# Hybrid attention and gated-MLP layer on eight cores: order of the first projections, of attention A's steps, and layout of weights in DRAM

### What is the reference?

```python
# one layer; the latent path ("group 1" in the kernel) runs first, then the context path ("group 0")
sh1, sc1, ga1, sh2, sc2, ga2 = split(silu(cond) @ w_mod + b_mod, 6)
h = rms_norm(x, g_attn_pre) * (1 + sc1) + sh1             # 1024 x 2048
qa, ka, va, qb, kb, vb = project(h, w_in)                 # 2048 x 4608: 8 + 8 + 8 + 8 + 2 + 2 heads of 128
oa = neighbourhood_attention(qa, ka, va, cache_a_k, cache_a_v, rpb)   # heads A: window of 8 x 16, learned bias
ob = attend(rope(norm(qb)), [cache_b_k, rope(norm(kb))], [cache_b_v, vb])   # heads B: grouped queries
x += ga1 * rms_norm(concat(oa, ob) @ w_out, g_attn_post)
h = rms_norm(x, g_ffn_pre) * (1 + sc2) + sh2
x += ga2 * rms_norm(conv_ffn(h, w_up, conv_w, conv_b, w_down), g_ffn_post)
# context path: the same without the window, the bias, rope and the cache
```

### What was edited?

Four things are changed together. (1) vA0 is computed like qA0 and kA0 on hS, without the shift, ahead of the shift blocks (`v1_mm`, `v1_out`); the shift's share, the same row for all tokens, is made by one more projection of the shift (`v_bias`) and added by GpSimd (`v_fix`). (2) The shift blocks come as half blocks by rows, eight loads of 1 MB into two halves of WX_AT, and are used between the projections' steps (`mod_half`). (3) Cached keys and values, the bias table and the taps are loaded earlier; attention A starts ahead of kvB. In attention A, `a_t` (transposes on TensorE, copy on ScalarE) stands ahead of `a_s`. (4) The host lays out the weights and the caches so that each partition's part of a block is one contiguous row; w_up is loaded with one transfer a block instead of two, the caches with one instead of two.

```diff
 def plan_weights(p):
-    first = [("c", 1, 0, s0), ("qA0", s1), ("c", 1, 1, s2), ("c", 1, 2, WX_AT), ("c", 1, 3, E_AT), ("kA0", s0), ("c", 0, 0, s2), ("c", 0, 1, WX_AT),
-             ("c", 0, 2, E_AT), ("c", 0, 3, s2), ("vA0", WX_AT), ("kvB", s2), (2, 0), (2, 1), ("qB0", s0), (2, 2), ("qB1", s2), (2, 3),
-             (3, 0), (3, 1), ("kA1", s0), (3, 2), (3, 3), ("vA1", s2), (4, 0), (4, 1), ("qA1", s0), (4, 2), (4, 3)]
+    first = [("c", 1, 0, s0), ("qA0", s1), ("c", 1, 1, s2), ("c", 1, 2, WX_AT), ("c", 1, 3, E_AT), ("kA0", s0), ("vA0", s2),
+             *(("h", jb, k, WX_AT + 8 * k) for jb in range(4) for k in range(2)),
+             ("kvB", WX_AT), ("qB0", s0), (2, 0), ("qB1", s2), (2, 1), (2, 2), (2, 3), (3, 0), ("kA1", s0), (3, 1), (3, 2), ("vA1", s2),
+             (3, 3), (4, 0), ("qA1", s0), (4, 1), (4, 2), (4, 3)]
...
-MODS = {"qA0": (), "kA0": (), "vA0": (), "kvB": ((2, 0), (2, 1), (2, 2)), "qB0": ((2, 3), (3, 0)), "qB1": ((3, 1), (3, 2)),
-        "kA1": ((3, 3), (4, 0)), "vA1": ((4, 1), (4, 2), (4, 3)), "qA1": ()}
+MODS = {"qA0": (), "kA0": (), "vA0": (), "kvB": ((2, 0), (2, 1)), "qB0": ((2, 2), (2, 3)), "qB1": ((3, 0), (3, 1)),
+        "kA1": ((3, 2), (3, 3), (4, 0)), "vA1": ((4, 1), (4, 2), (4, 3)), "qA1": ()}
...
 def plan_steps():
...
-    for i in range(8):
-        p.add("k1_mm", i, b, ...)
-        p.add("k1_out", i, b)
-        if i in (2, 5):
-            mod_col(0, i // 3, 6, 7)
-    mod_col(0, 2, 6, 7)
-    mod_col(0, 3, 6, 7)
+    halves = shift()                       # mod_half of half 0, then mod_half of half 1 and mod_col, for each of 4 blocks
+    for i in range(16):
+        b = i % 6
+        if i < 8:
+            p.add("k1_mm", i, b, ...)
+            p.add("k1_out", i, b)
+        else:
+            p.add("v1_mm", i - 8, b, ...)
+            p.add("v1_out", i - 8, b)
+        if i in (6, 8, 10, 12, 14):
+            next(halves)
+    for n in range(5, 8):
+        next(halves)
+        if n == 5:
+            p.add("bias_load", 0)
     p.add("shift_T")
     for k, nm in enumerate(("kA0", "qA0")):
         p.add("fix_mm", ...)
+    p.add("v_bias", 2, ...)
+    for k, nm in enumerate(("kA0", "qA0")):
+        p.add("fix_part", nm, k)
+        p.add("fix", nm, ...)
+    p.add("cv_load", 0)
+    p.add("v_fix")
...
+    p.add("ca", 0, 194, 5, ...)
+    p.add("bias_mask", 0)
     modulate(1, 0, 0, 512)
     modulate(1, 0, 512, 1024, "act")
...
     def attn_A(g, half, ready):
         for i in range(n + 4):
+            if 0 <= i - 3 < n:
+                p.add("a_t", key, j, ...)
             if i < n:
                 p.add("a_s", key, i, ...)
             if 0 <= i - 1 < n:
                 p.add("a_p", units[i - 1], i - 1)
-            if 0 <= i - 3 < n:
-                p.add("a_t", key, j, ...)
             if 0 <= i - 4:
                 p.add("a_o", key, j, ...)
...
         sA = Side(attn_A(g, 0, lambda h: True), 32 * 1.5 + 4 if g else 12.0)
+        while first and sA.t < 9.0:
+            sA.step()
...
         # tensor_engine
+            def v1_mm(t, b, u):
+                for c in range(16):
+                    m = e.matmul(out=bank(b), lhsT=hS[:, c, t * 128:(t + 1) * 128], rhs=W[:, c, :], start=c == 0, stop=c == 15)
+            def v_bias(b, u):              # shB: the shift's column broadcast to 128 columns
+                q.wait_ge(*to("shB", 0))
+                for c in range(16):
+                    m = e.matmul(out=bank(b), lhsT=shB[:, c, :], rhs=W[:, c, :], start=c == 0, stop=c == 15)
...
         # gpsimd_engine
-                if kind == "col":
-                    e.dma_start(out=W, in_=w_mod3[:, :, c0:c0 + 512])
-                elif kind == "in":
-                    e.dma_start(out=W, in_=w_in3[:, :, IN_COL[arg]:IN_COL[arg] + 512])
...
-                    for k, c0 in enumerate((i0 * 128, DFF + i0 * 128)):
-                        e.dma_start(out=W[:, :, 256 * k:256 * k + n * 128], in_=w_up3[:, :, c0:c0 + n * 128])
...
+                e.dma_start(out=mb(a, n), in_=w_flat[kind](arg))
+            def v_fix():
+                q.wait_ge(*to("vb_out", 0))
+                for t in range(NT):
+                    q.wait_ge(*(to("k_fix", 3) if t < 4 else to("q_fix", 3)))
+                    q.wait_ge(*(to("vf_a", t) if t % 2 else to("vf_d", t)))
+                    e.tensor_tensor(out=vA[:, 2 + t, :, :], in0=vf[t], in1=vbias, op=ALU.add)
...
 # host
+def _blocks(w, n):                         # w_in, w_out, the columns of w_mod: block, partition, row chunk, column
+    k, m = w.shape
+    return np.ascontiguousarray(w.reshape(k // 128, 128, m // n, n).transpose(2, 1, 0, 3).reshape(m // n, 128, k // 128 * n))
```

More of the change, by code:

```diff
@@ L216, in w_pump @@
                 return
-            under = [w[0] for w in self.w[max(0, i - 14):i] if w[4] < at + size and at < w[4] + w[3]]
+            under = [w[0] for w in self.w[max(0, i - 24):i] if w[4] < at + size and at < w[4] + w[3]]
             if any(n not in self.w_end for n in under):
@@ L259, in plan_weights @@
                     p.w_add("c%d_%d" % (e[1], e[2]), "col", (e[1], e[2]), 16, e[3])
+                elif e[0] == "h":
+                    p.w_add("h%d_%d" % (e[1], e[2]), "half", (e[1], e[2]), 8, e[3])
                 elif isinstance(e[0], str):
-                    p.w_add("in%d%s" % (g, e[0]), "in", e[0], 16, e[1], ("S",) if e[0] == "kvB" else ())
+                    p.w_add("in%d%s" % (g, e[0]), "in", e[0], 16, e[1])
                 else:
-                    p.w_add("m%d_%d" % e, "mod", e, 16, WX_AT if e == (2, 1) else s1)
+                    p.w_add("m%d_%d" % e, "mod", e, 16, s1)
             homes = (s2, s1, s0, WX_AT)
@@ L316, in mod_col @@
     def mod_col(v, jb, b, tb):
[L317 to L321, removed]
+        key = (v, jb)
+        ub = p.bank((b,), (("mc_part", key),))
+        ut = p.bank((tb,), (("mc_sum", key),))
+        p.ring["part"] = p.ring.get("part", 0) + 1
+        if v == 0:
+            p.add("mod_half", jb, 0, b, ub)
+            p.w_done("h%d_0" % jb, ("mh_full", (jb, 0)))
+            yield
+            p.add("mod_half", jb, 1, b, ())
+            p.w_done("h%d_1" % jb, ("mh_full", (jb, 1)))
+        p.add("mod_col", key, b, tb, ub, ut, p.ring["part"])
+        if v == 1:
+            p.w_done("c%d_%d" % key, ("mc_full", key))
+        yield
     q_use = {}
     for jb in range(4):
-        mod_col(1, jb, 6, 7)
+        next(mod_col(1, jb, 6, 7))
         p.add("scale_h", jb)
@@ L335, in plan_steps, with shift @@
         p.add("q1_out", i, i)
-    for i in range(8):
-        b = i % 6
-        p.add("k1_mm", i, b, p.bank((b,), (("kf_a" if i % 2 else "kf_d", i),)))
-        p.add("k1_out", i, b)
-        if i in (2, 5):
-            mod_col(0, i // 3, 6, 7)
-    mod_col(0, 2, 6, 7)
-    mod_col(0, 3, 6, 7)
+    p.add("taps", p.bank((7,), (("taps", 0),)))
+    p.add("ck_load", 0, 194)
+    def shift():
+        for jb in range(4):
+            yield from mod_col(0, jb, 6, 7)
+    halves = shift()
+    for i in range(16):
+        b = i % 6
+        if i < 8:
+            p.add("k1_mm", i, b, p.bank((b,), (("kf_a" if i % 2 else "kf_d", i),)))
+            p.add("k1_out", i, b)
+        else:
+            p.add("v1_mm", i - 8, b, p.bank((b,), (("vf_a" if i % 2 else "vf_d", i - 8),)))
+            p.add("v1_out", i - 8, b)
[5 more added lines that the diff above has]
+            p.add("bias_load", 0)
     p.add("shift_T")
     for k, nm in enumerate(("kA0", "qA0")):
-        p.ring["part"] += 1
-        p.add("fix_mm", nm, 2 + k, p.bank((2 + k,), (("fx_part", nm),)))
+        p.add("fix_mm", nm, k, p.bank((k,), (("fx_part", nm),)))
+    p.add("v_bias", 2, p.bank((2,), (("vb_out", 0),)))
+    for k, nm in enumerate(("kA0", "qA0")):
+        p.add("fix_part", nm, k)
+        p.add("fix", nm, 3 + k, p.bank((3 + k,), (("fx_sum", nm),)), p.newstat(8))
+    p.add("cv_load", 0)
+    p.add("v_fix")
+    for nm in ("kA0", "qA0"):
         p.w_done("in1" + nm, ("fx_full", nm))
+    p.w_done("in1vA0", ("vb_full", 0))
+    p.add("ca", 0, 194, 5, p.bank((5,), (("ca_out", 0),)))
+    p.add("bias_mask", 0)
     modulate(1, 0, 0, 512)
     modulate(1, 0, 512, 1024, "act")
[L352 to L361, removed]
+    p.add("rope_in")
     def cache_A(g, half, at, b):
-        p.add("ca_load", half, at)
+        p.add("ck_load", half, at)
+        p.add("cv_load", half)
         def go():
@@ L471, in attn_A @@
         for i in range(n + 4):
+            if 0 <= i - 3 < n:
+                j = i - 3
+                key = units[j]
+                who = ("a_pt_a", "a_pt_d")[g and half and j % 2]
+                p.add("a_t", key, j, who, p.bank((4,), ((who, key),)), units[j - 2] if j >= 2 else None)
+                yield 0.45 if g else 0.25
             if i < n:
@@ L537, in plan_steps @@
         for k, nm in enumerate(("qA0", "kA0", "vA0")):
-            if first and k < 2:
+            if first:
                 continue
[L540 to L549, removed]
```

(121 more changed lines are left out.)

152 lines of the change are left out of this document (67 added, 85 removed).

### What did one profiled run look like?

The page is one execution under the profiler, slowest core; times in us unless marked ns, Lnnn a source line. Parts: engine busy times, 40 slices in busy tenths (PEclk is TensorE's granted clock), DMA queues, the critical chain, the costliest instruction groups (busy, mean ns, idle before and its releaser), DMA issues.

```text
span 3129.5 us, 41095 instructions; the slowest of 8 cores (3096.9 to 3129.5 us)
## 1 busy us (share of the span) xinstructions
PE 2920.4 (93%) x15468; PEld 1397.5 (45%) x15468; DVE 1289.2 (41%) x1952; ACT 998.8 (32%) x1707; POOL 289.1 (9%) x317
## 2 busy tenths in 40 slices
PE   3768999889999999999999999989999999999997
PEld 2324555444444444444444444544444444444443
DVE  2125723645440443443445245435540442443445
ACT  3035676444322220210225145344322220220223
POOL 0012510000001001001000000000000001001001
PEclk9879999999999999999998899989999999999999
DMA  9989767675959659749757896684957637657648
GB/s 203 152 119 158 120 101 114 85 155 134 101 74 110 70 74 108 77 66 131 82 88 161 130 159 100 104 165 131 116 66 91 81 52 95 76 69 90 74 67 118
DMA packets 362711, 333.71 MB, mean 107 GB/s; under 512 B 43478, under 2 KB 343302, under 8 KB 354582
## 3 DMA queue, kind: packets, MB, share of 16 engines
q0 software_dynamic: 331536, 263.48, 66.3%
q1 hardware_dynamic: 30982, 67.60, 7.0%
HBM read 533.68 MB, written 44.07 MB: 185 GB/s over the span
## 4 chain that ended last, share of the span: by engine, by line
PE 83%; DMA 7%; ACT 3%; DVE 3%; issue 2%; another core or an unknown queue 1%; POOL 0%; SPq 0%; ACTq 0%; DVEq 0%; POOLq 0%
PE PS L1225 39%; PE PS L1239 18%; PE PS L1052 8%; PE PS L1199 7%; PE PS L1049 4%; DMA M<-w_mod 3%; PE PS L1161 1%; PE PS L1179 1%; DMA M<-xs 1%; PE PS L961 1%; DMA yp<-M 1%; DMA M<-w_in 1%; DMA M<-xp 1%; PE PS L926 1%; PE PS L1122 1%
## 5 line engine op out<-in xcount | busy, mean ns | idle before, releaser
L1225 PE MATMUL PS<-M 128*128 128x512 bf16 x5632 | 1220.5, 380 | 9.6 <-ACT M L1439 5.8
L1225 PEld LDWEIGHTS PS<-M 128*128 128x128 bf16 x5632 | 551.2, 98 | 676.8 <-issue 16.0
L1239 PE MATMUL PS<-M 128*128 128x512 bf16 x2816 | 622.4, 384 | 0.0
L1821 DVE SCALAR_TENSOR_TENSOR M<-PS,taps,M 128x1023 f32<-128x1023 f32 (+1 forms) x176 | 225.5, 1281 | 768.4 <-ACT M L1450 768.4
L1450 ACT ACTIVATE M<-PS,taps 128x1024 f32<-128x1024 f32 x176 | 211.9, 1205 | 936.1 <-PE PS L1225 936.1
L1239 PEld LDWEIGHTS PS<-M 128*128 128x128 bf16 x2816 | 277.5, 99 | 339.4 <-issue 33.5
L1052 PE MATMUL PS<-M 128*128 128x512 bf16 x1536 | 401.3, 393 | 10.3 <-DMA M<-w_in 9.0
L1824 DVE SCALAR_TENSOR_TENSOR M<-PS,taps,M 128x1023 f32<-128x1023 f32 (+1 forms) x176 | 225.5, 1281 | 18.7 <-DVE M L1821 0.5
L1199 PE MATMUL PS<-M 128*128 128x512 bf16 x1024 | 227.9, 384 | 1.6 <-ACT M L1407 0.8
L1841 DVE TENSOR_TENSOR M<-PS,M 128x512 f32<-128x512 f32 x192 | 126.9, 687 | 238.3 <-PE PS L1239 238.3
L1898 POOL DMA_DIRECT2D M<-w_up x96 | 109.7, 1149 | 1192.5 <-PE PS L1225 634.2
(11 more groups left out here) (185 smaller groups left out, 2089.3 us busy)
## 6 DMA issues: line engine op xcount, KB each, us to landing
M<-w_up POOLq DMA_DIRECT2D x80, 1024.0 KB, 18.3
M<-w_mod POOLq DMA_DIRECT2D x24, 2048.0 KB, 26.5
M<-w_down POOLq DMA_DIRECT2D x32, 1408.0 KB, 13.9
M<-w_in POOLq DMA_DIRECT2D x18, 2048.0 KB, 24.3
M<-xs SPq DMA_DIRECT2D x16, 1024.0 KB, 12.8
M<-w_out POOLq DMA_DIRECT2D x8, 2048.0 KB, 21.4
M<-xp SPq DMA_DIRECT2D x16, 1024.0 KB, 9.0
ys<-M SPq DMA_DIRECT2D x8, 1024.0 KB, 6.1
```

The lines of the kernel that those rows point to most:

```text
L1225: m = e.matmul(out=bank(pb + tb), lhsT=W[:, c, hf * 256 + ci * 128:hf * 256 + (ci + 1) * 128], rhs=hT[:, c, tb * 512:(tb + 1) * 512], star ...
L1239: m = e.matmul(out=bank(b), lhsT=gT[:, k, t * 128:(t + 1) * 128], rhs=W[:, k, :], start=k == 0, stop=k == 10)
L1821: e.scalar_tensor_tensor(out=a3[:, :, 1:ln], in0=p3[:, :, 0:ln - 1], scalar=taps[:, 0, ch:ch + 1], in1=a3[:, :, 1:ln], op0=ALU.mult, op1=A ...
```

### How long did it take before?

| | before |
|---|---|
| median of 3 runs | 3114.57 us |
| lowest | 3114.09 us |
| profiled execution, its own time | 3131.09 us |
| span of the profile (slowest core, core 3) | 3129.5 us |
| TensorE busy (PE) | 2920.4 us, 93% |
| VectorE (DVE), ScalarE (ACT), GpSimd (POOL) busy | 1289.2, 998.8, 289.1 us |
| chain that ended last, by engine | PE 83%, DMA 7%, ACT 3%, DVE 3%, issue 2% |

### Did it help?

Slower: a run takes 2.2% more time than it did.

The changed kernel takes 3189.06 us (median of 5 runs) against 3118.16 us (median of 5; the first 3 of them gave the 3114.57 us above); the ratio is 1.0225, 95% interval 1.0181 to 1.0269. It is slower by about 70 us; whether by more than 2% the interval leaves open. Comparisons leave out executions in which the cores of a die ran at a much lower granted clock; of the sixth experiment hardly any other were had, so it is read from its trace and from its cores at full clock.

The account below looks back on a forecast made before the run. Bound by weight transfers and waits for them before 320 us, by TensorE after. Terms: 7 + 17 + 20 = 44 us, plus a few us from a steadier clock, giving 3066 us, range 3035 to 3102.

Parts of the forecast that it names:

- Six blocks stand ahead of TensorE's first work; they load faster: 7 us gained.: Kernel start: four scale blocks, qA0, kA0 take 12.5 us each instead of 13.7 us, gaining 7 us.
- Moving vA0 ahead of the shift fills a hole: 17 of 37 us come back.: TensorE's waits between 150 and 300 us for shift, kvB and modulation blocks, 37 us: some 17 us come back.
- the new place: After the last vA0 matmul: half blocks, shift's transposes, fixes, bias matmuls, GpSimd additions; the rest of the 37 us returns there.
- Copy of the transposed probabilities ahead of the exponential: 20 us.: Local attention: TensorE waits 16.8 and 12.3 us for ScalarE's copy; put first, it saves two thirds, 20 us.
- A few us from a steadier clock.: Granted clock: a steadier one gives a few us on top of the summed 44 us.
- Loads wait for their two homes and for GpSimd's additions, and the kernel ends at 3130 us: Half blocks' two 1 MB homes and GpSimd's additions before qB0's load cost more than vA0's early start gives: 3130 us.

Follow-up runs that it names:

- the sixth experiment: Changed kernel with gaps in its first five blocks and chain filled with kvB, three loads now asked for before vA0's additions; lowest 3163.66 us, no verdict.

### Why was the prediction wrong?

**The main cause of the slowdown.** The kernel got slower by some 70 us, 53 us of it at equal granted clock (spans of 3163.7 against 3110.4 us on cores at 0.972 to 0.976). 44 to 45 of these 53 us are one thing: the new layout turned the packets of the weight queue from 1 KB into 16 KB, and the queue of the input tiles then got too small a share of the transfer engines that both use. The tiles, which every later step needs, took a median of 38.1 us a load to land instead of 14.5 us, and the first matmul of qA0 came 44 us later. It was shown twice, in opposite ways. With a gap of 64 bytes after every 2 KB in the five weight blocks that are loaded first, so that only packet size changed back, the changed kernel fell from 3189 to 3129.4 us. With all rows contiguous but the weight loads held back until the tiles had landed, it fell to 3131.9 us. At equal clock these spans are 3119.1 and 3119.8 us. In the old kernel the contiguous rows alone delayed the same matmul by 47 us. The Trainium skill's page "DMA: Bandwidth & Descriptors", section "Queues, rings and completion order", states that each engine goes round the queues packet by packet; the traces agree: between 20 and 40 us the tile queue moved 201 packets to the weight queue's 197 when weight packets were 16 KB, and 703 to 715 when they were 1 KB.

**"Six blocks stand ahead of TensorE's first work; they load faster: 7 us gained."** This is the step that failed. The rate was right: 166 GB/s against 150 where weights run alone (forecast 168 against 153). Something could be won there, since in the old kernel TensorE waited 7.6 us for qA0's weights when the tiles were in; how much is not shown. But the sum had no term for what else was on the engines, and so took the landing of the tiles as unchanged. In place of 7 us won stood 44 to 45 us lost at equal clock (57 to 60 us by the time of the slowest core), and the start was then bound by the tiles.

**"Moving vA0 ahead of the shift fills a hole: 17 of 37 us come back."** The hole was filled: in the variant with small early packets TensorE is busy for 62.0 of the 65 us between 123 and 188 us. The time was not won. Behind the shift there is now a chain of small steps, which vA0's 29 us of matmuls had covered; between 188 and 255 us TensorE stands for 38 us. The prediction saw the new place, but priced it at the 20 us that it did not count as won. Some 4 us of the chain are VectorE's: its addition to q and a copy for the bias mask took 8.3 us instead of 4.1 us on core 4 while GpSimd added the shift's share to vA0. With the transposes' reordering alone worth 5 to 10 us, and the kernel 9 to 12 us over the old one once its early packets were small, what is left of the change costs some 14 to 22 us if the parts add up, which is an estimate and not a run.

**"Copy of the transposed probabilities ahead of the exponential: 20 us."** Right in its direction, but mis-sized: alone, this reordering made the old kernel faster by 0.3% (0.2 to 0.5%), some 10 us, and by 5 us at equal clock. The waits for the copy fell by 14 us on one core, and 8 us came back as waits of the weighted sum for its output bank; the forecast looked at one wait of an engine pair and not at what ScalarE would do later in turn.

**"A few us from a steadier clock."** They did not come: the granted clock was 0.66 to 0.82 in the new hole between 225 and 300 us, much as in the old ones (0.58 to 0.80).

**"Loads wait for their two homes and for GpSimd's additions, and the kernel ends at 3130 us", named as the way to the other side.** It was half right: GpSimd did keep a load waiting behind its additions, which cost 22.5 us of waiting once the chain was filled. But it was not what made the kernel slower. The variant with small early packets ended near the 3130 us, at 3129.4, but in the main for another reason: behind qA0 TensorE waited there 22 us for VectorE and ScalarE steps, and 8.4 us for the half blocks.

**What stays open.** The last 10 us over the old kernel were not recovered. Filling the chain with the first token tiles of kvB (3131.8 us) brought a wait of 22 us for a gate block; asking for that block earlier as well took this wait away and brought one of 16 us for the rope table, which landed late beside large weight packets. That filling the chain alone gives nothing is shown; for the second step the times leave it open (a median span of 3116 against 3118 us at equal clock). That removing all of these waits together would give the 10 us was not tried. Nor is it shown why the slowest core of the changed kernel ran at a lower clock in three of four executions, which goes with the rest of the 70 us.

### What carries over to other kernels?

Making one queue's rows long is also a decision on how that queue shares the engines: look at what else is in flight in those microseconds and which of the two is needed first, and hold the large loads back until the small urgent ones have landed, or keep their packets small there. A faster transfer counts only where that transfer ends the wait. When work is moved to fill one hole, look at which chain it had been covering. When two times differ by 2%, compare cores of equal clock before giving the whole difference to the change.

### What did the runs show of the hardware?

- The share of two transfer queues went by packets: with 1 KB weight packets the tile queue moved 8.8 of 11.5 MB in 50 us, with 16 KB packets 2.5 of 8.8 MB, and with 1 KB restored 8.8 of 11.6 MB. From 20 to 40 us, with both queues at work, the weight queue moved 197 packets to the tile queue's 201 at 16 KB, and 715 to 703 with 1 KB restored; in the kernel before 923 to 630.
- A cast transfer with 16 KB rows was only a tenth faster than one with 1 KB rows (166 against 150 GB/s).
- VectorE slowed while GpSimd added: the addition to q, the same 128x1024 instruction, had a median of 874 ns before and 1752 ns after on core 4, in the stretch in which `v_fix` runs. In the kernel whose chain was filled with kvB, GpSimd's additions paused from 226.7 to 229.4 us on core 0: the first of the four instructions, which overlapped them, took 1397 ns, and the median of the four was 742 ns. The Trainium skill's page "SBUF — State Buffer", section "Who interferes with whom", names one port pair that VectorE and GpSimd hold in turn; these durations fit it.
